# A hybrid encoder block on one core: the second half of the first attention gate's projection is placed between the forward and the backward gates of the last channel group

## The chip, the core and the metric

The kernel runs on one core of a Trainium2 chip. A core has five engines that each work through their own queue in order and meet only at semaphores: PE (TensorE, matrix products), DVE (VectorE, elementwise work and scans), ACT (ScalarE, activations and copies), POOL (GpSimd) and SP (SyncE, which here issues the large transfers). The metric is the device time of one execution in microseconds, a median of several runs. Less is better.

## What is computed

One layer of an encoder block on 1024 tokens of width 1024. The part that matters here is the mixer: one input projection feeds an attention branch and a recurrent branch, and two sigmoid gates merge them. Cut to that:

```python
proj = h @ w_in
q, k, v, xr, yr, g_attn, g_lru = jnp.split(proj, IN_SPLITS, axis=-1)
...
xc = lax.conv_general_dilated(xr, conv_w, ...) + conv_b
a_f, u_f = rglru_coeffs(xc, lru_w_a[0], lru_b_a[0], lru_w_x[0], lru_b_x[0], lru_lambda[0])
a_b, u_b = rglru_coeffs(xc, lru_w_a[1], lru_b_a[1], lru_w_x[1], lru_b_x[1], lru_lambda[1])
_, h_fwd = lax.associative_scan(linear_combine, (a_f, u_f), axis=1)
_, h_bwd = lax.associative_scan(linear_combine, (a_b, u_b), reverse=True, axis=1)
lru = (h_fwd + h_bwd) * jax.nn.gelu(yr)
merged = sigmoid(g_attn) * (attn @ w_attn_branch) + sigmoid(g_lru) * (lru @ w_lru_branch)
return merged @ w_out
```

`rglru_coeffs` makes, for one direction, `r = sigmoid(xc @ w_a + b_a)` and `i = sigmoid(xc @ w_x + b_x)` with block-diagonal weights, then `a = exp(-8 r softplus(-lam))` and `u = sqrt(1 - a^2) * i * xc`. After the mixer come a residual add, a router that chooses tokens for 16 experts, and the experts, whose 400 MB of weights are streamed from memory.

## The kernel before

Stages run one after another, each a block that all five engines leave together: front (norms, q, k, v), attention, the recurrent branch (`stage_lru`, from line 1220), the merge (`stage_merge`, from line 1460), output projection with router (`stage_out`), experts (`stage_experts`). At the end of a block each engine branches (line 1226 for the recurrent one) and waits for the others.

A product in fp32 is made of three matmuls: each operand is split into a high part (ACT, line 276 for weights) and a low part (DVE, line 285), and PE takes high by high, low by high and high by low. A projection of 128 output channels by 1024 tokens is `project` (line 298): 2 halves of the tokens, 8 chunks of the depth, 3 products, so 48 matmuls of 128x128 by 512. A fetched unit of weights yields two such items; item 0 of a pair goes to the PSUM tile `ps_x`, item 1 to `ps_y`, and each has its own slot in a ring of two split weights. `pair_done` counts finished projections.

The recurrent branch goes over 8 channel groups (`j`, 0 to 7). In each, PE's own order is: project item 0 of the next unit into `ps_x`; the forward gates (12 matmuls, line 1436, into `ps_gate_a` and `ps_gate_x`); project item 1 into `ps_y`; the backward gates (12 matmuls into the same two PSUM tiles). The backward gates wait for `tanh_f`, that is until ACT has read the forward gates out of those tiles. For `j` under 7 the next unit is the next group's pair ("xy": recurrence input and GeLU input). For `j` = 7 it is ("ga", 0), the first 256 channels of the attention branch's gate; its item 0 is projected ahead of the forward gates as in the other groups, and its item 1 comes after the loop. Behind that stands item 0 of ("gl", 0), the recurrent branch's gate, into `ps_x`; it waits for `gate_tanh` 1, the moment at which ACT has read ("ga", 0) item 0 out of `ps_x`.

ACT's own order for a group is: split the high part of a later item; the forward direction (tanh of both gate tiles, lines 1291 and 1295, exp 1298, tanh 1300, square 1302); another split; the backward direction (the same five operations, when `gates_b` says that the backward gates are in PSUM); in all groups but the last the high parts for the next group; then two square roots (line 1331); then the GeLU of the next group (line 1284). After the last group's square roots come the tanh of ("ga", 0) item 0 (line 1338, which releases `gate_tanh` 1), the high part of ("gl", 0) item 1, and the tanh of ("ga", 0) item 1 (line 1343), which waits until DVE has finished the last group (`lru_done` 8). Where consecutive activations use different function tables, an ACT_TABLE_LOAD stands between them.

DVE's order for a group: low parts of the split weights, two combinations for each direction (lines 1364 and 1367), then the two scans (lines 1417 and 1421), their sum and the product with the GeLU (line 1425, which releases `lru_done`).

Of the kernel before, what the change touches and what calls it, by code (L numbers as in the profile page):

```python
# [26 lines left out]
KC = D // P  # L27
# [1192 lines left out]
def stage_lru(b, g):  # L1220
# [5 lines left out]
    with ExitStack() as ctx:  # L1226
# [3 lines left out]
        sem = {n: b.sem("lru_" + n) for n in names}  # L1230
# [9 lines left out]
        ps_x, ps_y = g.ps_proj[:, 0:2, :], g.ps_proj[:, 2:4, :]  # L1240
        ps_ga, ps_gx = b.ps("ps_gate_a", [P, 2, HALF], ctx), b.ps("ps_gate_x", [P, 2, HALF], ctx)
        flat = lambda t: t[:, :, :].rearrange("p a n -> p (a n)")
# [6 lines left out]
        @block.sync  # L1249
        def _(sp):  # L1250
            b.fetch_until(sp, "xy", KC - 1)
# [176 lines left out]
        @block.tensor  # L1428
        def _(pe):
            def gates(j, way, done):  # L1430
                for a, out in ((0, ps_ga), (1, ps_gx)):
                    w = 2 * way + a
                    for h in range(2):
                        cols = slice(h * HALF, (h + 1) * HALF)
                        for m, (l, r) in enumerate(((wg_hi, xc_hi), (wg_hi, xc_lo), (wg_lo, xc_hi))):
                            last = nc.tensor.matmul(out[:, h, :], l[:, w, :], r[:, cols], start=(m == 0), stop=(m == 2))
                last.then_inc(sem[done], 1)

            for j in range(KC):

                kind, n = ("xy", j + 1) if j + 1 < KC else ("ga", 0)
                pe.wait_ge(sem["conv_done"], j + 1)
                b.project(flat(ps_x), kind, n, 0, g.h_hi, g.h_lo)
                pe.wait_ge(sem["wg_lo"], j + 1)
                pe.wait_ge(sem["xc_lo"], j + 1)
                if j:
                    pe.wait_ge(sem["tanh_b"], 2 * j)
                gates(j, F, "gates_f")
                if j + 1 < KC:
                    pe.wait_ge(sem["gelu_done"], j + 1)  # L1450
                    b.project(flat(ps_y), kind, n, 1, g.h_hi, g.h_lo)
                pe.wait_ge(sem["tanh_f"], 2 * j + 2)
                gates(j, B, "gates_b")
            pe.wait_ge(sem["gelu_done"], KC)
            b.project(flat(ps_y), "ga", 0, 1, g.h_hi, g.h_lo)
            pe.wait_ge(g.gate_tanh, 1)
            b.project(flat(ps_x), "gl", 0, 0, g.h_hi, g.h_lo)

# [966 lines left out]
```

## Time and profile before

| | us |
|---|---|
| median of 3 runs | 2154.72 |
| lowest and highest | 2152.97, 2156.53 |
| the profiled execution, its device time | 2153.53 |
| its span in the trace | 2151.7 |
| PE busy | 2048.0 (95% of the span) |
| DVE busy | 1624.6 (76%) |
| ACT busy | 1261.2 (59%) |

The device time holds 1.8 us more than the span of the trace. The matmuls of the trace are pipelined: one starts 0.227 us after the one before it while its own modelled length is 0.39 us, so the distance of starts is the measure of what a matmul costs, and the length tells how long after the last start its result is there. Times in timelines are from the start of the span; a bracket at the end of a row gives the idle time of the engine ahead of it and what ended it. Waits without a number beside them were already met.

### The profile page before, as it was taken

Reading aid. Unit: us, or ns where it says so; the run is one execution under the profiler, and the core shown is the slowest. Engines: PE = TensorE matmul, PEld = TensorE weight load, DVE = VectorE, ACT = ScalarE, POOL = GpSimd, SP = SyncE. Lnnn points to the kernel's source line nnn. Section 1 sums busy time; section 2 is a strip of 40 time slices with the busy share of each in tenths; the row PEclk is TensorE's granted clock in tenths of the full one; section 3 lists DMA queues with packets and bytes.
Section 4 is the critical chain, followed back from the end, with each engine's and each line's share of the span. In section 5 each row is a group of like instructions: output and inputs, shape, how many; then the busy total and the mean of one; then the engine's idle time right before and its main releaser. Section 6 shows DMA issues by size and latency. Waiting matters only on the chain.

```text
span 2151.7 us, 26217 instructions
## 1 busy us (share of the span) xinstructions
PE 2048.0 (95%) x10035; PEld 1688.4 (78%) x10035; DVE 1624.6 (76%) x1586; ACT 1261.2 (59%) x1173; POOL 143.8 (7%) x122
## 2 busy tenths in 40 slices
PE   6999989999999999895599999999999999999998
PEld 4777977888878888784488888888888888888886
DVE  5767656588865532556788899899998898888986
ACT  4422155477754322333377777777777777777774
POOL 3000000000000000002000000000000000000000
PEclk8999999999999999997799999999999999999999
DMA  8665120311012211236599999999999999999994
GB/s 282 182 185 160 40 60 2 84 44 45 25 51 93 82 49 59 70 118 225 187 371 383 385 384 381 392 384 384 381 389 387 383 382 383 391 384 389 383 380 160
DMA packets 245818, 511.01 MB, mean 237 GB/s; under 512 B 8012, under 2 KB 64760, under 8 KB 245752
## 3 DMA queue, kind: packets, MB, share of 16 engines
q1 hardware_dynamic: 236544, 484.32, 61.4%
q0 software_dynamic: 6608, 19.40, 3.6%
q10 hardware_dynamic: 2600, 6.38, 1.3%
q8 instruction: 45, 0.74, 0.1%
q14 instruction: 21, 0.17, 0.0%
HBM read 486.48 MB, written 16.78 MB: 234 GB/s over the span
## 4 chain that ended last, share of the span: by engine, by line
PE 51%; DMA 0%; DVE 0%; issue 0%; POOL 0%; ACT 0%; POOLq 0%
PE ps_gu L2291 32%; PE ps_down L2291 16%; PE ps_turn L2286 2%; DMA moe_x<-h_rows,slot_token 0%; POOL out_x L2271 0%; DVE moe_x_lo L2207 0%; ACT moe_x_hi L2173 0%; DVE moe_y L2230 0%; POOLq L2269 0%; POOLq L1729 0%
## 5 line engine op out<-in xcount | busy, mean ns | idle before, releaser
L2201 DVE TENSOR_TENSOR h_lo<-tiles,h_hi 128x2048 fp32r<-128x2048 f32 x252 | 566.0, 2288 | 70.5 <-ACT h_hi L2168 68.9
L2168 ACT ACTIVATE h_hi<-tiles 128x2048 fp32r<-128x2048 f32 x252 | 468.9, 1912 | 78.9 <-PE ps_down L2291 46.7
L2201 DVE TENSOR_TENSOR third_split<-tiles,third_split 128x2048 fp32r<-128x2048 f32 x128 | 287.5, 2287 | 41.3 <-ACT third_split L2168 40.3
L2168 ACT ACTIVATE third_split<-tiles 128x2048 fp32r<-128x2048 f32 x128 | 238.2, 1911 | 39.0 <-PE ps_down L2291 25.7
L2291 PE MATMUL ps_gu<-h_hi,moe_x_hi 128*128 128x512 f32 x640 | 250.6, 392 | 1.4 <-DVE moe_x_lo L2207 1.4
L2291 PE MATMUL ps_gu<-h_hi,moe_x_lo 128*128 128x512 f32 x640 | 249.3, 390 | 0.0
L2291 PE MATMUL ps_gu<-h_lo,moe_x_hi 128*128 128x512 f32 x640 | 248.9, 389 | 0.0
L2291 PE MATMUL ps_gu<-third_split,moe_x_hi 128*128 128x512 f32 x768 | 239.6, 393 | 0.0
L298 PE MATMUL ps_projected<-h_hi,hi_ring 128*128 128x512 f32 x496 | 193.9, 391 | 1.9 <-ACT tiles L1338 0.6
L298 PE MATMUL ps_projected<-h_hi,lo_ring 128*128 128x512 f32 x496 | 193.0, 389 | 0.0
L298 PE MATMUL ps_projected<-h_lo,hi_ring 128*128 128x512 f32 x496 | 193.0, 389 | 0.0
L285 DVE TENSOR_TENSOR lo_ring<-tiles,hi_ring 128x1024 fp32r<-128x1024 f32 x68 | 82.9, 1223 | 136.9 <-ACT hi_ring L276 136.8
L276 ACT ACTIVATE hi_ring<-tiles 128x1024 fp32r<-128x1024 f32 x68 | 71.3, 1054 | 160.9 <-PE ps_projected L298 119.8
L2291 PEld LDWEIGHTS ps_gu<-third_split,moe_x_hi 128*128 128x128 f32 x768 | 141.8, 188 | 27.9
L2291 PE MATMUL ps_down<-h_hi,moe_h_hi 128*128 128x512 f32 x384 | 152.4, 397 | 0.0
L2291 PE MATMUL ps_down<-h_hi,moe_h_lo 128*128 128x512 f32 x384 | 149.9, 390 | 0.0
L2291 PE MATMUL ps_gu<-third_split,moe_x_lo 128*128 128x512 f32 x384 | 149.8, 390 | 0.0
L2291 PE MATMUL ps_down<-h_lo,moe_h_hi 128*128 128x512 f32 x384 | 149.5, 389 | 0.0
L2291 PEld LDWEIGHTS ps_gu<-h_hi,moe_x_hi 128*128 128x128 f32 x640 | 120.2, 188 | 25.9 <-issue 1.6
L2291 PEld LDWEIGHTS ps_gu<-h_hi,moe_x_lo 128*128 128x128 f32 x640 | 120.1, 188 | 25.2
L2291 PEld LDWEIGHTS ps_gu<-h_lo,moe_x_hi 128*128 128x128 f32 x640 | 120.2, 188 | 24.4
L2271 POOL DMA_INDIRECT out_x<-moe_y,slot_token x15 | 54.0, 3598 | 953.5 <-DVE moe_y L2230 953.5
(360 smaller groups left out, 3768.3 us busy)
## 6 DMA issues: line engine op xcount, KB each, us to landing
tiles<-in_w_gate SPq DMA_DIRECT2D x64, 2048.0 KB, 10.1
tiles<-in_w_up SPq DMA_DIRECT2D x64, 2048.0 KB, 10.8
tiles<-in_w_down SPq DMA_DIRECT2D x64, 2048.0 KB, 11.0
tiles<-in_w_ada SPq DMA_DIRECT2D x24, 1024.0 KB, 8.4
tiles<-in_w_in SPq DMA_DIRECT2D x17, 1024.0 KB, 5.3
tiles<-in_w_in SPq DMA_DIRECT2D x16, 512.0 KB, 5.3
tiles<-in_w_lru_branch SPq DMA_DIRECT2D x8, 1024.0 KB, 5.1
v<-v ACTq DMA_DIRECT2D x48, 128.0 KB, 2.4
```

What stands on the lines that cost most here:

```text
L276: self.nc.scalar.activation(self.shaped(self.hi, kind, k % 2), self.item(kind, n, i), ACT.Copy).then_inc(self.hi_ready, 1)
L285: self.nc.vector.tensor_tensor(self.shaped(self.lo, kind, k % 2), self.item(kind, n, i), self.shaped(self.hi, kind, k % 2).bitcast(F32), A ...
L298: last = self.nc.tensor.matmul(out2[:, cols], w[:, c, :], a[:, c, cols], start=(c == 0 and w is whi and a is moving_hi), stop=(c == KC - 1 ...
L2168: nc.scalar.activation(half(w_hi(t), i), half(raw_tile(g, t), i), ACT.Copy).then_inc(hi_ready, 1)
L2201: nc.vector.tensor_tensor(half(w_lo(t), i), half(raw_tile(g, t), i), half(w_hi(t), i).bitcast(F32), ALU.subtract).then_inc(lo_ready, 1)
L2271: nc.gpsimd.indirect_dma_start(out[0] if e < E - 1 else half_rows, bass.IndirectOffsetOnAxis(to, 0), y[:, cols], None, compute_op=ALU.add) ...
L2286: ins = nc.tensor.transpose(dst[:, c * P:(c + 1) * P], src[:, c * P:(c + 1) * P], ident)
L2291: ins = nc.tensor.matmul(bank, a, w(t)[:, cols], start=start and m == 0, stop=stop and m == 2)
```

## The change

For the last group (`j` = 7) item 1 of ("ga", 0) is projected where the other groups project their item 1: behind the forward gates and ahead of the backward gates. The wait for `gelu_done` goes with it and asks for the same count, 8. Nothing is added or removed, no other engine's program is altered, and all groups now have one form.

```diff
@@ -1446,13 +1446,10 @@
                 if j:
                     pe.wait_ge(sem["tanh_b"], 2 * j)
                 gates(j, F, "gates_f")
-                if j + 1 < KC:
-                    pe.wait_ge(sem["gelu_done"], j + 1)
-                    b.project(flat(ps_y), kind, n, 1, g.h_hi, g.h_lo)
+                pe.wait_ge(sem["gelu_done"], j + 1)
+                b.project(flat(ps_y), kind, n, 1, g.h_hi, g.h_lo)
                 pe.wait_ge(sem["tanh_f"], 2 * j + 2)
                 gates(j, B, "gates_b")
-            pe.wait_ge(sem["gelu_done"], KC)
-            b.project(flat(ps_y), "ga", 0, 1, g.h_hi, g.h_lo)
             pe.wait_ge(g.gate_tanh, 1)
             b.project(flat(ps_x), "gl", 0, 0, g.h_hi, g.h_lo)
```

On PE, around the seam of forward and backward gates in the last group, the order before is as follows. `ps_gate_a` and `ps_gate_x` are the gates' PSUM tiles, `xc` the convolved input, `wg` the gate weights; what stands in brackets is what the row waits for.

```order
L1436 MATMUL ps_gate_x<-xc_hi,wg_hi 128x512
L1436 MATMUL ps_gate_x<-xc_lo,wg_hi 128x512
L1436 MATMUL ps_gate_x<-xc_hi,wg_lo 128x512
L1436 MATMUL ps_gate_a<-xc_hi,wg_hi 128x512 [waits lru_tanh_f]
L1436 MATMUL ps_gate_a<-xc_lo,wg_hi 128x512
L1436 MATMUL ps_gate_a<-xc_hi,wg_lo 128x512
```

The first three rows are the last of the forward gates; the backward gates follow at once. With the change the same place on PE reads (`ps_projected` is `ps_x` and `ps_y` together, `h` the normalised input, the rings hold the split weights):

```order
L1436 MATMUL ps_gate_x<-xc_hi,wg_hi 128x512
L1436 MATMUL ps_gate_x<-xc_lo,wg_hi 128x512
L1436 MATMUL ps_gate_x<-xc_hi,wg_lo 128x512
L298 MATMUL ps_projected<-h_hi,hi_ring 128x512 [waits split_ready,lru_gelu_done]
L298 MATMUL ps_projected<-h_lo,hi_ring 128x512
L298 MATMUL ps_projected<-h_hi,lo_ring 128x512
```

The 48 matmuls that begin there now stand between the two sets of gates. The other end of the move, on PE, is ahead of the projection that waits for `gate_tanh`. With the change its neighbours are:

```order
L1436 MATMUL ps_gate_x<-xc_hi,wg_hi 128x512
L1436 MATMUL ps_gate_x<-xc_lo,wg_hi 128x512
L1436 MATMUL ps_gate_x<-xc_hi,wg_lo 128x512
L298 MATMUL ps_projected<-h_hi,hi_ring 128x512 [waits split_ready,gate_tanh]
L298 MATMUL ps_projected<-h_lo,hi_ring 128x512
L298 MATMUL ps_projected<-h_hi,lo_ring 128x512
```

Before, the 48 matmuls of ("ga", 0) item 1 stood between those gates and that projection; now nothing does.

## Rows read from the trace of the kernel before

**Rows 1.** Timeline of PE, last group: start us, us, engine line op out<-in [idle before <-releaser].
```profile
598.78 0.39 PE L1436 MATMUL ps_gate_x<-xc_hi,wg_lo 128*128 128x512 f32 x1
601.38 0.78 PE L1436 MATMUL ps_gate_a<-xc_hi,wg_hi 128*128 128x512 f32 x1 [2.21 <-ACT tiles L1295]
...
605.60 0.39 PE L1436 MATMUL ps_gate_x<-xc_hi,wg_lo 128*128 128x512 f32 x1
...
616.48 0.39 PE L298 MATMUL ps_projected<-h_hi,lo_ring 128*128 128x512 f32 x1
617.47 0.50 PE L298 MATMUL ps_projected<-h_hi,hi_ring 128*128 128x512 f32 x1 [0.60 <-ACT tiles L1338]
...
628.27 0.39 PE L298 MATMUL ps_projected<-h_hi,lo_ring 128*128 128x512 f32 x1
629.13 0.47 PE L298 MATMUL ps_projected<-h_hi,hi_ring 128*128 128x512 f32 x1 [0.48 <-PEq L1226]
```

**Rows 2.** Timeline of ACT, last group, from the GeLU to the release of ps_x.
```profile
597.34 1.03 ACT L1284 ACTIVATE lru_t<-ps_projected 128x1024 f32<-128x1024 f32 x1
...
605.19 1.06 ACT L1302 ACTIVATE tiles<-tiles 128x1024 f32<-128x1024 f32 x1
606.15 1.10 ACT L1291 ACTIVATE tiles<-ps_gate_a,hb 128x1024 f32<-128x1024 f32 x1
...
611.77 1.28 ACT L1331 ACT_TABLE_LOAD   x1
...
616.39 1.02 ACT L1338 ACTIVATE tiles<-ps_projected 128x1024 f32<-128x1024 f32 x1
...
623.71 1.03 ACT L1343 ACTIVATE tiles<-ps_projected 128x1024 f32<-128x1024 f32 x1 [5.35 <-DVE lru_t L1425]
```

**Rows 3.** Timeline of PE, the group before: a projection, backward gates, the next projection.
```profile
571.81 0.39 PE L298 MATMUL ps_projected<-h_hi,hi_ring 128*128 128x512 f32 x1
...
582.69 0.39 PE L1436 MATMUL ps_gate_a<-xc_hi,wg_hi 128*128 128x512 f32 x1
...
585.18 0.39 PE L1436 MATMUL ps_gate_x<-xc_hi,wg_lo 128*128 128x512 f32 x1
585.41 0.39 PE L298 MATMUL ps_projected<-h_hi,hi_ring 128*128 128x512 f32 x1
```

**Rows 4.** Timeline of ACT, the group before: the backward direction's first operation.
```profile
585.61 1.12 ACT L1291 ACTIVATE tiles<-ps_gate_a,hb 128x1024 f32<-128x1024 f32 x1 [1.60 <-PE ps_gate_x L1436]
```

**Rows 5.** Timeline of DVE: low part of the moved projection's weights; the block's last operation.
```profile
586.23 1.22 DVE L285 TENSOR_TENSOR lo_ring<-tiles,hi_ring 128x1024 fp32r<-128x1024 f32 x1
...
623.59 1.22 DVE L285 TENSOR_TENSOR lo_ring<-tiles,hi_ring 128x1024 fp32r<-128x1024 f32 x1
```

**Rows 6.** Stretches: busy us of PE, PEld, DVE, ACT, POOL; granted clock; DMA share, GB/s.
```profile
601.38:604.90 3.52, 3.52 (x8) 2.79 (x9) 3.45 (x4) 3.47 (x3) 0.00 (x0) 0.52 0.00 0
617.47:628.50 11.03, 11.03 (x48) 8.93 (x48) 7.24 (x6) 1.92 (x2) 0.00 (x0) 1.00 0.01 1
884.61:888.00 3.39, 3.39 (x16) 3.39 (x17) 1.75 (x2) 2.83 (x2) 0.17 (x1) 0.52 0.60 126
291.21:294.00 2.79, 2.79 (x14) 2.30 (x15) 0.21 (x1) 0.63 (x2) 0.00 (x0) 0.50 0.00 0
```

**Rows 7.** Waits of PE over the span: who waited for whom, us in total, times, longest.
```profile
PE ps_choice L2050 <- DVE best_lists L1953: 37.9, 1, 37.9
...
PE ps_gate_a L1436 <- ACT tiles L1295: 2.2, 1, 2.2
```

**Rows 8.** Stretches as in Rows 6: the long wait, then the experts.
```profile
1004.00:1041.90 37.90, 0.02 (x1) 0.00 (x1) 35.45 (x83) 7.79 (x5) 17.95 (x4) 0.50 0.21 80
1053.33:2151.70 1098.37, 1088.80 (x4984) 902.45 (x4984) 967.98 (x559) 801.19 (x538) 82.71 (x46) 1.00 1.01 373
```

**Rows 9.** Waits of SP's queue: longest first.
```profile
SPq L2097 <- DVE h_lo L2201: 615.9, 124, 7.2
...
SPq L1226 <- PEq L1226: 68.1, 1, 68.1
```

## The prediction

> **What bounds the kernel now.** I read four views, in this order. First the waits of PE over the whole span [rows 7]: the engine is 95% busy, so a change of its order can win only what it waits. The largest wait is 37.9 us for the router's choice; at the place of the change there is one of 2.2 us, for ACT's reading of the forward gates. Second, the timeline of PE around the last channel group [rows 1]. It shows three small losses: 2.21 us of idle ahead of the backward gates, backward gates that run at a slower pace until 604.90 [rows 6], and 0.60 us of idle ahead of the projection of ("gl", 0) at 617.47. Third, the timeline of ACT beside it [rows 2]. The reader is to see that from 606.15, when it starts the backward direction, to 617.41, when it has read ("ga", 0) item 0, ACT has no idle bracket at all. ACT, not PE, sets the time 617.47. PE reaches that point 0.6 us early. Last, the granted clock [rows 6] and what lies behind the block: the end of the block is PE's last matmul of ("gl", 0) item 0, started at 628.27 [rows 1], and from there the program goes on at 629.13.
>
> So at this place two paths end almost together: PE's (backward gates, then 48 matmuls) and ACT's (backward direction, square roots, one tanh). Both start at the backward gates.
>
> **The change, part by part.** *The moved projection can start at once.* It waits for the GeLU, which ends at 597.34 + 1.03 = 598.37 [rows 2], and for the low part of its weights, done at 586.23 + 1.22 = 587.45 [rows 5]. The forward gates' last matmul starts at 598.78, so with the pitch of 0.227 us the projection starts at 599.01. It runs without a wait, and the 2.21 us of idle are gone.
>
> *Its cost is known from the group before.* There a projection starts at 571.81 and the backward gates behind it at 582.69: 48 matmuls in 10.88 us. The gates take 585.41 - 582.69 = 2.72 us [rows 3]. So the backward gates start at 599.01 + 10.88 = 609.89 (their own wait, for the forward tanh, ended at 601.38 in the trace [rows 1]) and the last of the twelve starts 2.49 us later (585.18 - 582.69), at 612.38. With its length of 0.39 us the result is there at 612.77.
>
> *ACT then waits.* Before, the backward gates lay in PSUM at 605.60 + 0.39 = 605.99, just as ACT came free of the forward direction [rows 1, 2]. Now ACT has ended the forward direction at 606.25 and has nothing else to do: the next operation in its queue is the tanh of the backward gates, and behind it are queued the square roots, the tanh that frees `ps_x` and the high part of the next weights. The group before shows how soon it starts: the last gate matmul ends at 585.57 and ACT starts at 585.61 [rows 3, 4]. So it starts at 612.81 instead of 606.15, which is 6.66 us later. ACT is idle for those 6.56 us, and PE's earlier projection is of no use to it.
>
> *The chain behind is ACT's alone.* From the start of the backward direction to the release of `ps_x` it took 617.47 - 606.15 = 11.32 us: five operations, a table load, two roots, another table load, the tanh [rows 2]. No part of it waits for PE, and the two conditions of the last tanh are met long before. The 11.32 us stay. The projection of ("gl", 0) starts at 612.81 + 11.32 = 624.13 instead of 617.47.
>
> *PE now waits 624.13 - 612.77 = 11.36 us.* Before, 48 matmuls covered this chain to within 0.60 us; the move has taken the cover away. That is the main term: **+6.66 us**. A check from PE's side: both ways hold 13.60 us of matmuls between 599.01 and the start of ("gl", 0). Before, the rest was 617.47 - 599.01 - 13.60 = 4.86 us (two idle stretches and the slow gates); now it is 624.13 - 599.01 - 13.60 = 11.52 us, and the difference is 6.66 again.
>
> *The clock.* After the wait of 2.21 us the trace shows a granted clock of 0.52 between 601.38 and 604.90 [rows 6]: the lower of the two levels, 1.2 GHz, and then 2.4 GHz again. Eight matmuls took 3.52 us instead of 8 x 0.227 = 1.81, a loss of 1.71 us. This loss goes with the wait. But a wait of 11.36 us stands ahead of ("gl", 0) now. The wait of 4.28 us that ends at 884.61 and that of 4.67 us that ends at 291.21 are each followed by about 3 us at the lower level (clock 0.52 and 0.50) [rows 6]. I take the same 3.5 us of slow work, +1.71 us on a projection that had 11.03 us at clock 1.00. The removed loss is already in the 6.66, because the new start of ACT was built at the full pace. So the clock adds **+1.71 us**, from both sides: at least 0 if the clock stays up, at most 3.4 if the slow stretch is twice as long, for which this trace has no case behind so dense a stretch.
>
> On the size of the slow start the Trainium skill, page "TensorE: Matmul & The Clock Gate", section "Part 1: The HAM clock gate", reports some 16 slow matmuls for a kernel of 512 columns and a count that varies from run to run. The row here shows 8 behind the short wait. By 16 of them the clock term would be an estimated 3.3 us, within the upper end just named.
>
> *The second gate item and DVE.* The tanh of ("ga", 0) item 1 and the last low part are released by DVE's end of the group [rows 2, 5]. DVE needs the backward direction from ACT, so both move by the same 6.66 us: to 630.37 + 1.03 = 631.40 and 630.25 + 1.22 = 631.47. PE ends ("gl", 0) item 0 not before 635. PE's end at 628.27 covered them by over 3 us, and it still does; if they were not, they would show at the end of the block.
>
> *Sum in this block.* ("gl", 0) item 0 ended its slots at 628.27 + 0.23 = 628.50; now 624.13 + 11.03 + 1.71 = 636.87. The block ends **8.37 us** later.
>
> *Does anything behind absorb it?* SP has stood at the end of the block for 68.1 us [rows 9], so no transfer of the merge starts earlier; the whole program behind is shifted. The 37.9 us wait is no slack: DVE is busy 35.45 of those 37.90 us, with the router's selection, which needs all that PE did before [rows 7, 8]. In the experts PE is busy 1088.80 of 1098.37 us, and SP's queue waits 615.9 us in 124 waits for buffers to come free, so the weights' transfers are held by the consumers, not the reverse [rows 8, 9]. I count nothing back. Span 2151.7 + 8.4 = 2160.1; device time of such an execution 2153.53 + 8.4 = 2161.9. The median of the runs shown is 1.19 above the profiled one, so I set 2154.72 + 8.4 = 2163.1 us.
>
> **The rivals.** *Faster: PE's idle is what is paid for.* If ACT could release `ps_x` by the time PE gets there, PE would go through 10.88 + 2.72 + 10.88 us from 599.01 and end at 623.49, 5.0 us sooner than 628.50: 2149.7 us. For it speaks that the move does fill the only large wait of this stage. It decides at 612.6: by then ACT must have done the tanh of line 1338. That holds only if this tanh stood ahead of the backward direction, and it stands behind [rows 2]. The general rule for it is in the Trainium skill, "Perfetto Trace Analysis", section "Optimization Strategies": keep the matmul engine as utilised as possible. Chance 0.04.
>
> *Absorbed later.* A wait of PE behind this block, ended by something that doesn't depend on it (a transfer started earlier), would take up the shift, wholly or by over half: 2155 to 2159. The transfers of the block are the only candidate, and they are idle here (share 0.01 [rows 6]). Chance 0.04.
>
> *Clock not as assumed.* With no slow start the shift is 6.7 us, 2161.4; with a slow stretch of twice the length 10.1 us, 2164.8. Phases of the clock at later waits may also fall otherwise by such an amount. Chance 0.17 together.
>
> *The forecast itself*, 2163.1: 0.75.
>
> **How the numbers follow.** The forecast's own scatter is that of the runs, 1.8 us to either side of the median. With the clock's ends this gives 2161.4 - 1.9 = 2159.5 and 2164.8 + 2.2 = 2167.0, and 0.08 is left out for the two other rivals, with some more for a term that I miss. A difference under 0.2% (4.3 us) is about what a measurement of this kernel can't tell from no change. Faster by more: 0.04. Within: 0.05. Slower by more: 0.91.
>
> **What the profile of the changed kernel would show.** PE's wait ahead of the backward gates is gone and they run at clock 1.00, starting near 609.9. ACT has one new wait of about 6.6 us at line 1291, ended by PE. PE waits about 11.4 us for ACT's line 1338, and its first matmuls behind that have a pitch of 0.43 us for some 3.5 us. The long wait for the router's choice keeps 37.9 us. I am wrong if ACT starts the backward direction near 606, if PE's wait at line 298 is under 5 us, or if the experts end less than 7 us later although the merge started 8 us later.

## The result and the profile after

| | before | with the change |
|---|---|---|
| median, us | 2154.51 (6 runs, 2152.97 to 2156.53) | 2164.71 (6 runs, 2162.11 to 2165.78) |
| device time of the profiled execution | 2153.53 | 2162.11 |
| its span | 2151.7 | 2160.3 |

The ratio is 1.0044, with a 95% interval from 1.0034 to 1.0054. The difference of the medians is 10.2 us; by the ratio the kernel is 9.5 us slower, 7.3 to 11.6 by its interval. The prediction said 2163.1 us, 2159.5 to 2167.0.

The program reaches the place of the change 0.89 us earlier in this profile than in the one of before: the GeLU of line 1284 starts at 596.45, against 597.34 [rows 2]. This arises in the stages in front, which the change does not touch. Times called "aligned" below have such a difference taken out, so that the GeLU starts at 597.34.

PE's timeline with the change (start us, us, engine, line, operation, out<-in, idle before and its releaser), to be held against [rows 1]:

```profile
609.00 0.39 PE L1436 MATMUL ps_gate_a<-xc_hi,wg_hi 128*128 128x512 f32 x1
...
611.50 0.39 PE L1436 MATMUL ps_gate_x<-xc_hi,wg_lo 128*128 128x512 f32 x1
623.23 0.79 PE L298 MATMUL ps_projected<-h_hi,hi_ring 128*128 128x512 f32 x1 [11.35 <-ACT tiles L1338]
623.82 0.63 PE L298 MATMUL ps_projected<-h_lo,hi_ring 128*128 128x512 f32 x1
...
636.48 0.39 PE L298 MATMUL ps_projected<-h_hi,lo_ring 128*128 128x512 f32 x1
637.34 0.47 PE L298 MATMUL ps_projected<-h_hi,hi_ring 128*128 128x512 f32 x1 [0.48 <-PEq L1226]
```

The wait of 2.21 us ahead of the backward gates has gone: they start at 609.00, 609.89 aligned, directly behind the moved projection. Behind them PE waits 11.35 us for line 1338, where it had waited 0.60 us [rows 1]. The merge starts at 637.34, 638.23 aligned, instead of 629.13: the block has become 9.10 us longer.

ACT's timeline of the same stretch, to be held against [rows 2]:

```profile
604.32 1.06 ACT L1302 ACTIVATE tiles<-tiles 128x1024 f32<-128x1024 f32 x1
611.92 1.11 ACT L1291 ACTIVATE tiles<-ps_gate_a,hb 128x1024 f32<-128x1024 f32 x1 [6.54 <-PE ps_gate_x L1436]
...
622.15 1.02 ACT L1338 ACTIVATE tiles<-ps_projected 128x1024 f32<-128x1024 f32 x1
...
629.48 1.03 ACT L1343 ACTIVATE tiles<-ps_projected 128x1024 f32<-128x1024 f32 x1 [5.35 <-DVE lru_t L1425]
```

ACT has one new wait, 6.54 us, ended by the backward gates. From the start of the backward direction to PE's release it takes 623.23 - 611.92 = 11.31 us, as before (11.32).

The granted clock in three stretches of this profile (stretch, its us, busy us of PE, PEld, DVE, ACT, POOL with counts, granted clock, DMA share, GB/s), to be held against [rows 6]:

```profile
611.90:623.23 11.33, 0.00 (x0) 0.00 (x0) 5.63 (x4) 11.18 (x11) 0.00 (x0) 0.63 0.00 0
623.23:628.52 5.29, 5.29 (x13) 4.13 (x14) 5.19 (x5) 0.90 (x1) 0.00 (x0) 0.50 0.01 3
628.52:636.71 8.19, 8.19 (x37) 6.57 (x35) 2.06 (x2) 1.03 (x1) 0.00 (x0) 1.00 0.00 0
```

The projection behind the wait begins at the lower level, 1.2 GHz: 12 matmuls take 5.29 us where 12 take 2.72 at the upper one [rows 3]. The other 36 run at clock 1.00.

Behind the block PE's longest wait, the one for the router's choice, has its old length [rows 7].

```profile
PE ps_choice L2047 <- DVE best_lists L1950: 37.9, 1, 37.9
```

From the start of the merge to the end of the span it is 2160.3 - 637.34 = 1522.96 us, against 2151.7 - 629.13 = 1522.57. So the 8.6 us between the two spans are -0.89 (the stages in front) + 9.10 (this block) + 0.39 (all behind it).

### The profile page after: what moved, and what is told of

Its sections match the earlier page's. It is cut to its first block, busy times and chain, and to the rows that moved or that the text cites. A ratio compares the mean times of both kernels' runs of the same rounds, so it can differ in the third digit from the quotient of the medians.

```text
span 2160.3 us, 26217 instructions
## 1 busy us (share of the span) xinstructions
PE 2049.0 (95%) x10035; PEld 1688.8 (78%) x10035; DVE 1624.7 (75%) x1586; ACT 1260.9 (58%) x1173; POOL 143.5 (7%) x122
## 4 chain that ended last, share of the span: by engine, by line
PE 50%; DMA 0%; DVE 0%; issue 0%; POOL 0%; ACT 0%; POOLq 0%
PE ps_gu L2288 32%; PE ps_down L2288 16%; PE ps_turn L2283 2%; DMA moe_x<-h_rows,slot_token 0%; POOL out_x L2268 0%; DVE moe_x_lo L2204 0%; ACT moe_x_hi L2170 0%; DVE moe_y L2227 0%; POOLq L2266 0%; POOLq L1726 0%
## 5 line engine op out<-in xcount | busy, mean ns | idle before, releaser
L298 PEld LDWEIGHTS ps_projected<-h_hi,hi_ring 128*128 128x128 f32 x496 | 93.8, 189 | 33.8 <-ACT tiles L1338 11.8
## 6 DMA issues: line engine op xcount, KB each, us to landing
tiles<-in_w_gate SPq DMA_DIRECT2D x64, 2048.0 KB, 10.2
```

Of the source, the lines that this page charges most:

```text
L298: last = self.nc.tensor.matmul(out2[:, cols], w[:, c, :], a[:, c, cols], start=(c == 0 and w is whi and a is moving_hi), stop=(c == KC - 1 ...
```

## The experiments

Each ran beside the kernel before on the same chip. Single executions of one kernel scatter by some 2 us to either side, and a good part of that arises in the front stages. So three numbers are given: the median, the start of the merge (aligned, 629.13 before), and the rest of the span from there ("tail", 1522.57 before).

### Half-way positions: 18, 24 and 36 of the 48 matmuls ahead of the backward gates

The theory is that ACT's backward direction is not delayed until the backward gates are late for it. Then that part of the loss has a threshold, and the slow start behind PE's longer wait comes on top. The edit for 18 (6 chunks of 3 matmuls; 8 and 12 chunks for the others), against the kernel before and without the body of the loop over the chunks:

```diff
+            def project_part(chunks):
+                k = b.items[("ga", 0)] + 1
+                pe.wait_ge(b.split_ready, k + 1)
+                whi, wlo = (b.shaped(r, "ga", k % 2) for r in (b.hi, b.lo))
+                for step in chunks:
+                    half, c = divmod(step, KC)
...
                 gates(j, F, "gates_f")
+                pe.wait_ge(sem["gelu_done"], j + 1)
                 if j + 1 < KC:
-                    pe.wait_ge(sem["gelu_done"], j + 1)
                     b.project(flat(ps_y), kind, n, 1, g.h_hi, g.h_lo)
+                else:
+                    project_part(range(0, 6))
                 pe.wait_ge(sem["tanh_f"], 2 * j + 2)
                 gates(j, B, "gates_b")
-            pe.wait_ge(sem["gelu_done"], KC)
-            b.project(flat(ps_y), "ga", 0, 1, g.h_hi, g.h_lo)
+            project_part(range(6, 2 * KC))
```

> Of the moved projection only the first 18 matmuls (6 of 16 chunks) stand between forward and backward gates; the other 30 stay behind the backward gates. In the time of the kernel before they run from 599.01 to 603.09, so the backward gates are in PSUM at 605.97, before ACT is free at 606.25. Theory (what costs is that ACT's backward direction starts late, and PE's wait behind it): ACT starts the backward direction without a wait, as before; ps_x is released at the same time as before, PE waits 4.9 us for it instead of 0.6 and starts slow behind that wait. No 6.7 us: the span grows by the slow start only, 1.7 to 2.6 us, over the kernel before. Rival 1 (each matmul ahead of the backward gates costs its own time): 18 x 0.227 = 4.1 us more than before. Rival 2 (PE's wait ahead of the backward gates is worth its time): 2 to 4 us less than before.

> 24 matmuls (the first half of the tokens) ahead of the backward gates, 24 behind. Theory: the backward gates are in PSUM at 599.01 + 5.44 + 2.72 + 0.16 = 607.33, ACT starts 1.2 us late, PE waits 6.1 us for ps_x and starts slow behind it; span 1.2 + 1.7 to 2.6 = 2.9 to 3.8 us over the kernel before. Rival 1 (each matmul costs its own time): 5.4 us. Rival 2: 2 to 4 us less than before.

> 36 matmuls ahead of the backward gates, 12 behind. Theory: the backward gates are in PSUM at 599.01 + 8.16 + 2.72 + 0.16 = 610.05, ACT starts 3.9 us late, PE waits 8.8 us for ps_x and starts slow; span 3.9 + 1.7 to 2.6 = 5.6 to 6.5 us over the kernel before. Rival 1 (each matmul costs its own time): 8.2 us.

The first operation of the backward direction on ACT, with 18 matmuls moved:

```profile
608.05 1.10 ACT L1291 ACTIVATE tiles<-ps_gate_a,hb 128x1024 f32<-128x1024 f32 x1
```

with 24:

```profile
607.99 1.12 ACT L1291 ACTIVATE tiles<-ps_gate_a,hb 128x1024 f32<-128x1024 f32 x1 [1.11 <-PE ps_gate_x L1436]
```

and with 36:

```profile
612.37 1.12 ACT L1291 ACTIVATE tiles<-ps_gate_a,hb 128x1024 f32<-128x1024 f32 x1 [3.83 <-PE ps_gate_x L1436]
```

These profiles begin the stage at other times, so the bracket is what is to be compared: none, 1.11, 3.83, and 6.54 with all 48.

| matmuls moved | ACT's wait | PE's wait for `ps_x` | slow matmuls behind it | merge starts, aligned | tail | median against before |
|---|---|---|---|---|---|---|
| 0 | none | 0.60 | none (8 in the gates) | 629.13 | 1522.57 | |
| 18 | none | 4.70 | 12 | 631.60 | 1523.12 | 2157.39 - 2154.24 = +3.2 |
| 24 | 1.11 | 5.92 | 9 | 632.32 | 1522.56 | 2157.41 - 2154.24 = +3.2 |
| 36 | 3.83 | 8.63 | 11 | 635.31 | 1522.91 | 2160.94 - 2153.74 = +7.2 |
| 48 | 6.54 | 11.35 | 12 | 638.23 | 1522.96 | +10.2 |

A matmul counts as slow here when the next one starts more than 0.35 us after it. The paces are 0.43 and 0.23 us; the first matmul behind a wait takes 0.30 to 0.34 even at the upper level.

With 18 moved, PE's first wait is filled, ACT starts as early as before and `ps_x` is released at the same aligned time, 617.47. Yet the kernel is 3.2 us slower (ratio 1.0014, interval 1.0004 to 1.0024). The block is 2.47 us longer, and all of it is the slow start behind a wait that has grown from 0.60 to 4.70 us:

```profile
619.35 0.80 PE L298 MATMUL ps_projected<-h_hi,hi_ring 128*128 128x512 f32 x1 [4.70 <-ACT tiles L1338]
```

This rules out rival 2 of the expectation: the time won ahead of the backward gates only reappears as a wait behind them. The threshold can be worked out: PE is free at 599.01, ACT at 606.25, and the gates take 2.72 + 0.16 us, which leaves 4.36 us or 19 matmuls. From there on each matmul adds its own 0.227 us to ACT's wait: 5, 17 and 29 too many make 1.1, 3.9 and 6.6 us. Rival 1, each matmul at its own price from the first, would give +4.1, +5.4, +8.2 us of block length; measured are 2.47, 3.19, 6.18. The theory's ranges, 1.7 to 2.6, 2.9 to 3.8 and 5.6 to 6.5, hold all three. They had been written down for the whole span, though, and there they are missed twice: the profiled spans are 4.9, 3.8 and 8.8 us longer than before (the first and the last of these profiles enter the stage 1.88 and 2.28 us late). The medians, +3.2, +3.2 and +7.2, would not settle it alone: the intervals of their ratios, 0.9 to 5.2, 0.4 to 4.5 and 4.3 to 9.5 us, leave out rival 1 only for 24. What rules it out is ACT's wait and the length of the block.

### The slow start alone: the wait filled with matmuls

Against the changed kernel:

```diff
+            pe.wait_ge(sem["tanh_b"], 2 * KC - 1)
+            for m in range(40):
+                nc.tensor.matmul(ps_ga[:, m % 2, :], wg_hi[:, 0, :], xc_hi[:, 0:HALF], start=True, stop=True)
             pe.wait_ge(g.gate_tanh, 1)
             b.project(flat(ps_x), "gl", 0, 0, g.h_hi, g.h_lo)
```

> The changed kernel with 40 matmuls more, of no use (gate weights by convolved input into the tile of the gates, after ACT has read it), in PE's wait for ps_x; they end at about the time at which ps_x is released. Theory (the shift is 6.66 us of lateness and 2.4 us of slow matmuls behind the wait): the projection of the recurrent gate runs at clock 1.00 throughout in 11.0 us; the block ends 6.7 us later than in the kernel before instead of 9.1, and the span grows by 6 to 7 us. Rival (the slow start is not due to PE's idle ahead of it, or costs nothing at the end): span as in the changed kernel, 8.6 us over the kernel before.

The projection of the recurrent gate in this kernel, as one stretch:

```profile
624.25:635.28 11.03, 11.03 (x48) 8.94 (x48) 7.25 (x6) 1.93 (x2) 0.00 (x0) 1.00 0.00 0
```

It runs at clock 1.00 and takes 11.03 us, the very number of before [rows 6]. It starts at 624.14 aligned, as with the change alone (624.12), and the merge starts at 635.80: the block is 6.67 us longer, to be set against 6.66 of the sum. The tail is 1522.09. The median is 2161.56 against 2154.24 (ratio 1.0029, 1.0018 to 1.0041). So the change's 9.10 us in the block are 6.67 of lateness and 2.43 of slow matmuls, and PE's idle ahead of it is what makes them slow: the rival, no effect of the filling, is out.

### The cause of PE's wait removed: the tanh of line 1338 ahead of the backward direction

Against the changed kernel:

```diff
             for j in range(KC):
                 next_item(j, 0)
                 direction(j, F, "gates_f", "tanh_f", "scan_f")
+                if j == KC - 1:
+                    act.wait_ge(sem["lru_done"], KC - 1)
+                    act.wait_ge(b.pair_done, b.items[("ga", 0)] + 1)
+                    nc.scalar.activation(g.gate(0), flat(ps_x), ACT.Tanh, scale=0.5).then_inc(g.gate_tanh, 1)
                 next_item(j, 1)
                 direction(j, B, "gates_b", "tanh_b", "lru_done")
...
-            act.wait_ge(sem["lru_done"], KC - 1)
-            act.wait_ge(b.pair_done, b.items[("ga", 0)] + 1)
-            nc.scalar.activation(g.gate(0), flat(ps_x), ACT.Tanh, scale=0.5).then_inc(g.gate_tanh, 1)
```

> The changed kernel, and on ACT the tanh that frees ps_x stands between forward and backward direction, where ACT is idle for 6.5 us. Theory: PE's wait of 11.3 us at line 298 is gone, but ACT's backward direction still starts 6.6 us late, so the block ends with DVE's last operation and ACT's last tanh instead of with PE: about 2.8 us later than before, and PE, idle for about 8 us at the end of the block, starts slow (1.7 to 2.6 us). Span 4.5 to 5.4 us over the kernel before, 3 to 4 under the changed kernel. Rival (only PE's wait for ps_x counts, nothing else is late): 5 us less than before.

```profile
632.62 0.77 PE L298 MATMUL ps_projected<-h_hi,hi_ring 128*128 128x512 f32 x1 [8.30 <-PEq L1226]
```

PE's wait of 11.35 us for `ps_x` is gone, and an idle of 8.30 us stands at the end of the block, until the other engines are there. The last to finish are DVE, at 630.92 + 1.22 = 632.14, and ACT, with the tanh that was line 1343, at 632.06 (this profile's own times, in which the merge starts at 632.62):

```profile
630.92 1.22 DVE L285 TENSOR_TENSOR lo_ring<-tiles,hi_ring 128x1024 fp32r<-128x1024 f32 x1
631.04 1.02 ACT L1344 ACTIVATE tiles<-ps_projected 128x1024 f32<-128x1024 f32 x1 [6.38 <-DVE lru_t L1426]
```

The merge starts at 631.96 aligned, 2.83 later than before (2.8 expected), with ten slow matmuls at its head, which show in the tail, 1523.98. The median is 2158.46 against 2154.24, ratio 1.0020 (1.0010 to 1.0029), or +4.2 us. By the medians that is 6 us better than the change alone, by the two profiled spans 3.7, where 3 to 4 had been expected, and 5.3 by their blocks and tails, which leave out when the stage begins. It is not the 5 us gain of the rival. Two things are late because of the move: the release of `ps_x`, and the last group's own results. Curing the first shows the second.

### What would gain here

Taking the two cures apart and together from the kernel before. First only the tanh, here behind the backward direction and ahead of the square roots (the same three lines, placed after `direction(j, B, ...)`):

> The kernel before; on ACT the tanh that frees ps_x stands right behind the backward direction, ahead of the two square roots. PE's order is unchanged. Theory: ps_x is free at 612.8, PE's wait of 0.60 us is gone, the roots and DVE's end of the group come 1.0 us later and stay covered by PE: span 0.8 us under the kernel before. Rival (ACT's roots and DVE's scans set the end of the block): up to 1.0 us over it.

The block is 0.90 us shorter. The bracket of 0.60 us counts from the modelled end of the matmul ahead; by the starts, 616.48 and 617.47, the wait cost 0.99 - 0.23 = 0.76 us, and the first matmul behind it took 0.33 us to the next start instead of 0.23. The tail is 1521.98. The medians, 2153.47 and 2153.74, can't tell this from nothing (ratio 0.9999, 0.9990 to 1.0008).

Then with 18 matmuls ahead of the backward gates:

> 18 matmuls ahead of the backward gates and the tanh that frees ps_x right behind the backward direction. Theory: both waits of PE are covered, PE ends the block's last projection at 623.8 instead of 628.5, and the block now ends with DVE and ACT at about 626.3 instead of 629.1; PE is idle for 2.5 us there. Span 2.8 us under the kernel before if PE stays at the upper clock behind that wait, 0.2 to 1.1 under it if it starts slow. Rival (the end of the block is not late enough to matter, PE alone sets it): 4.9 us under the kernel before.

```profile
626.86 0.76 PE L298 MATMUL ps_projected<-h_hi,hi_ring 128*128 128x512 f32 x1 [2.29 <-PEq L1226]
627.42 0.63 PE L298 MATMUL ps_projected<-h_lo,hi_ring 128*128 128x512 f32 x1
```

The merge starts at 626.21 aligned, 2.92 us earlier than before; but PE has been idle for 2.29 us and starts slow, 7 matmuls in 3.12 us, and the tail is 1524.64 us instead of 1522.57. The medians differ by 0.3 us, which is nothing (ratio 0.9999, 0.9990 to 1.0008). The last step fills that wait too:

```diff
             b.project(flat(ps_x), "gl", 0, 0, g.h_hi, g.h_lo)
+            for m in range(9):
+                nc.tensor.matmul(ps_ga[:, m % 2, :], wg_hi[:, 0, :], xc_hi[:, 0:HALF], start=True, stop=True)
```

> The kernel with 18 matmuls ahead of the backward gates and the early tanh, and 9 matmuls of no use behind the block's last projection, to fill PE's wait of 2.3 us at the end of the block. Theory: the first matmuls of the merge run at clock 1.00 instead of 7 to 8 slow ones, the block ends 2.9 us earlier than in the kernel before, as without the filler, and the rest of the program takes 1522 to 1523 us from there instead of 1524.6; device time about 3 us under the kernel before, ratio 0.9986. Rival (the slow start belongs to the new block, not to the wait): no change against the kernel without filler, ratio 0.9999.

```profile
629.01 0.47 PE L298 MATMUL ps_projected<-h_hi,hi_ring 128*128 128x512 f32 x1 [0.48 <-PEq L1226]
629.31 0.40 PE L298 MATMUL ps_projected<-h_lo,hi_ring 128*128 128x512 f32 x1
```

(This profile enters the stage 2.57 us late; aligned, its merge starts at 626.44, 2.69 us earlier than before, where 2.9 was expected.) The second matmul of the merge follows after 0.30 us and the rest at full pace; the tail is 1522.39. The median is 2151.79 against 2154.03, ratio 0.9988 with an interval from 0.9979 to 0.9997: this kernel is faster than the one before, by 2.2 us of median and 0.6 to 4.5 by the interval. How much of that is due to the nine matmuls whose output nobody reads, the medians do not show: the intervals with and without them overlap. The profiles do: the first 48 matmuls of the merge take 10.97 us here and 12.45 without the nine, which is 1.48 us less, against a merge that starts 0.23 us later.

### Repeated profiles

> The changed kernel once more, for a second profile. Theory: PE waits 11.3 us at line 298 again, as ACT's chain has no part that varies; the number of slow matmuls behind the wait may differ from the 12 of the first profile. Span 8 to 12 us over a profile of the kernel before, ratio 1.0035 to 1.005.

The changed kernel again: ratio 1.0049 (1.0035 to 1.0062), PE's wait 11.35 us, 12 slow matmuls, block 9.14 us longer than before, tail 1522.83.

> The kernel before once more, for a second profile of it. Theory: the backward gates start 2.2 us after the forward gates, 7 or 8 of their 12 matmuls are slow, and PE waits 0.6 us for ps_x, in every profile. If the clock stays up in some executions, the backward gates end 1.7 us sooner, ACT is no sooner free, and the wait for ps_x is longer by as much: the block's end would not move.

The kernel before again: waits of 2.21 and 0.58 us and the merge at 629.12 aligned, within 0.01 of the first profile. One thing differs. The first three matmuls of the backward gates run at full pace, and only from the fourth on, 0.81 us after the start, do they turn slow (granted clock 1.00 from 601.58 to 602.39, then 0.50 to 605.58):

```profile
601.58 0.50 PE L1436 MATMUL ps_gate_a<-xc_hi,wg_hi 128*128 128x512 f32 x1 [2.21 <-ACT tiles L1295]
601.92 0.39 PE L1436 MATMUL ps_gate_a<-xc_lo,wg_hi 128*128 128x512 f32 x1
...
602.79 0.63 PE L1436 MATMUL ps_gate_a<-xc_lo,wg_hi 128*128 128x512 f32 x1
```

Over the twelve profiles the GeLU of line 1284 starts between 595.93 and 599.91. This spread of 4 us arises ahead of the changed place; it is about as large as that of the runs, and it is why the block's own length (31.79 and 31.78 us from GeLU to merge in the two profiles of before, 40.89 and 40.93 in the two of the change) tells more than a single total time.

## Why the prediction was right, point by point

*What bounds the place.* That ACT's chain and not PE's work sets the release of `ps_x` held: with 18 matmuls taken out of PE's way the release stayed at 617.47, and with the chain shortened PE came through.

*The moved projection starts at once, and ACT is 6.66 us late.* Predicted start of the backward gates 609.89, measured 609.89 aligned; of the backward direction 612.81, measured 612.81; of the last projection 624.13, measured 624.12. PE's wait was to be 11.36 us and was 11.35. With the clock kept up, the block's length grew by 6.67 us.

*The clock.* The mechanism was right and the term too small: 1.71 us set, 2.45 measured (the projection takes 636.71 - 623.23 = 13.48 us instead of 11.03), inside the stated ends of 0 and 3.4. With 2.45 in its place the sum gives 9.11 us for the block, and 9.10 were measured. What failed in size is the 3.5 us of slow work: it was 5.29. The size was taken from the 8 slow matmuls behind the wait of 2.21 us, and the two longer waits that the prediction also shows, 4.28 and 4.67 us, did not hint at more: behind them stand 3.39 and 2.79 us at the lower level [rows 6], and the granted clock is 1.00 again within 0.5 us after these stretches. In the runs here there were 7 or 8 slow matmuls behind waits of 2.2 to 2.3 us, and 9 to 12 behind waits of 4.7 to 11.4 us. For matmuls of 512 columns the 16 of the Trainium skill, page "TensorE: Matmul & The Clock Gate", section "Part 1: The HAM clock gate", did not occur. That page of the Trainium skill also says that the count varies from run to run of one kernel: it was 12 in both profiles of the changed kernel, and in the two profiles of the kernel before it was the place of the eight slow matmuls that differed.

*Gate item 1 and DVE stay covered.* Line 1343 starts at 630.37 aligned, as worked out, and PE ends the projection 7 us later. They are next in line: without PE's wait they end the block, as the experiment with the early tanh shows.

*Nothing behind absorbs it.* The wait for the router's choice stayed at 37.9 us and the tail at 1522.96, which rules out the rival of later absorption. The faster rival asked for line 1338 done by 612.6; it was done at 623.17, 624.06 aligned. Its price of 5.0 us was wrong as well: in the experiment with the tanh ahead of the backward direction that tanh was done at 607.18 aligned, and the kernel was still 4.2 us slower than before. The price counts PE's work alone, and there DVE and ACT ended the block.

*The median* moved by 10.2 us where 8.4 were forecast. The block gave 0.7 us more than worked out, nearly all of it the clock, and the tail 0.4, which is within the scatter of the tails. The remaining 0.7 us have no cause that the runs show; the interval, 7.3 to 11.6, is wider than that. The changed kernel run again lay 2164.27 - 2153.74 = 10.5 us above the one before. The forecast of 2163.1 came within 1.6 us of 2164.71 because the term that was too small is small beside the 6.66. The margins of the range, 1.9 and 2.2 us, are a little wider than the 1.8 that the prediction names for them; with 1.8 the measured median would lie inside as well.

## What to carry to other kernels

Ask of a gap on the busiest engine what the engine that ends it does next: if PE's wait for ACT is followed by work that ACT itself needs, filling the gap with other matmuls delays ACT, and the time comes back as a longer wait at the next handover. How much may be put ahead without making that engine late follows from the time at which it is free to take the output, here 4.4 us or 19 matmuls, not 48. Even 18 gained nothing here, because the cover was then missing behind the gates. So price a wait of PE of over 2 us with the slow matmuls behind it, which took 1.5 to 2.5 us more than at the upper clock here. They cost that time where PE's own work ends the stretch, as with 18 moved. Where another engine ends it they cost nothing: the slow gates of the kernel before were in PSUM at 605.99, ahead of ACT at 606.25, and without them `ps_x` was released no sooner.

## What the runs showed of the hardware that I had not expected

The slow start does not grow in proportion to the idle: 12 slow matmuls of 512 columns stood behind 4.70 us of idle and 12 behind 11.35, with 9 behind 5.92. Waits of 0.60, 0.79 and 1.21 us left the clock at 1.00. In the second profile of the kernel before, the clock fell after three matmuls had run at full pace, so the level can drop after work has resumed.

Matmuls that do nothing useful can be worth their time: nine of them in a 2.3 us wait took 1.48 us off the first 48 matmuls behind it. The tail was shorter by 1524.64 - 1522.39 = 2.25 us; the rest of that lies within the scatter of tails without a slow start at their head, 1521.98 to 1523.12. A gain of 2.2 us of median stood where there had been 0.3, a difference that the intervals don't separate from noise.
